# PSUM banks handed out by a table of expected holds instead of in turn, in a fused retention and RG-LRU kernel

### What does this kernel compute?

```python
# x (8, 8192, 1024) float32; one batch row per core; DEPTH = 1, CHUNK = 64, 4 retention heads
h = layer_norm(x, ln_in_g, ln_in_b)
proj = h @ w_in[layer]                     # 1024 -> 8192 columns
q, k, v, g_ret, x_lru, g_lru, m_ret, m_lru = jnp.split(proj, offsets, axis=-1)
qr = rotary(q.reshape(b, s, RET_HEADS, RET_QK_DIM))
kr = rotary(k.reshape(b, s, RET_HEADS, RET_QK_DIM))
ret = chunk_retention(qr, kr, v.reshape(b, s, RET_HEADS, RET_V_DIM))
ret = head_group_norm(ret, ret_gn_g[layer], ret_gn_b[layer]).astype(h.dtype)
ret_branch = (jax.nn.silu(g_ret) * ret) @ w_ret_proj[layer]
xc = causal_depthwise_conv(x_lru, conv_w[layer], conv_b[layer])
hl = rg_lru(xc, w_rg_a[layer], b_rg_a[layer], w_rg_x[layer], b_rg_x[layer], lru_lambda[layer])
lru_branch = (jax.nn.silu(g_lru) * hl) @ w_lru_proj[layer]
merged = (jax.nn.sigmoid(m_ret + b_merge[layer, 0]) * ret_branch
          + jax.nn.sigmoid(m_lru + b_merge[layer, 1]) * lru_branch)
y = merged @ w_out[layer]
h = layer_norm(DEEPNORM_ALPHA * h + y, ln_out_g[layer], ln_out_b[layer])
```

### What was edited?

Before, the n-th item took bank n mod 8. Now `Plan` keeps a rough clock while it lists the items: each item adds its length (`LENGTH`, 8 where nothing is given), the bank with the lowest time at which it is expected to be left is taken, and that time becomes the clock plus the hold of the item's kind, from `HELD`, for even and odd items apart. `before` is now the last item that had this bank. S still shares the bank of its T. The order of the items, their arithmetic, and all waits other than those of `bank_left` stay.

```diff
--- before.py
+++ after.py
@@ -39,6 +39,14 @@
     "PR": lambda c: [42 + 4 * c],
     "PL": lambda c: [43 + 4 * c],
 }
+
+
+
+
+LENGTH = {"TA": 2, "T": 1, "S": 1, "K": 1, "O": 2, "X": 2, "RA": 1, "RI": 1}
+HELD = {"TA": (20, 20), "QK": (12, 12), "V": (8, 8), "T": (30, 30), "K": (12, 12), "O": (23, 23), "G": (16, 16),
+        "X": (24, 24), "XL": (50, 64), "GL": (31, 26), "RA": (10, 19), "RI": (12, 21), "MR": (10, 62),
+        "ML": (18, 57), "PR": (26, 21), "PL": (25, 12), "F": (24, 20)}
 
 
 def order_of_items(n, put):
@@ -178,7 +186,10 @@
 
     def __init__(self, n):
         self.bank, self.before = {}, {}
-        nth, uses = [], []
+        uses = []
+        left = [0] * 8
+        last = [None] * 8
+        now = [0]
 
         def put(kind, t, i):
             key = (kind, t, i)
@@ -187,12 +198,16 @@
                     uses.append(((t, u), key))
             if kind in ("loadh", "loadx", "out"):
                 return
+            now[0] += LENGTH.get(kind, 8)
             if kind == "S":
                 self.bank[key] = self.bank[("T", t, i)]
                 return
-            self.bank[key] = len(nth) % 8
-            self.before[key] = nth[len(nth) - 8] if len(nth) >= 8 else None
-            nth.append(key)
+            b = min(range(8), key=lambda j: left[j])
+            now[0] = max(now[0], left[b])
+            left[b] = now[0] + HELD[kind][i % 2]
+            self.bank[key] = b
+            self.before[key] = last[b]
+            last[b] = key
 
         order_of_items(n, put)
         self.first, end = [], {}
```

### Where does the old version spend its time?

The page is one execution under the profiler, slowest core; times in us unless marked ns, Lnnn a source line. Parts: engine busy times, 40 slices in busy tenths (PEclk is TensorE's granted clock), DMA queues, the critical chain, the costliest instruction groups (busy, mean ns, idle before and its releaser), DMA issues.

```text
span 3004.7 us, 50520 instructions; the slowest of 8 cores (2994.4 to 3004.7 us)
## 1 busy us (share of the span) xinstructions
PE 2592.2 (86%) x12801; PEld 1266.6 (42%) x13056; DVE 1980.9 (66%) x3853; ACT 1624.3 (54%) x2625; POOL 1101.3 (37%) x1181
## 2 busy tenths in 40 slices
PE   0246898998989999898989989898989989899997
PEld 0013444444544444454444445444444435444443
DVE  1163667676676767676776767777686776767563
ACT  0152655646465665647465573746556474656641
POOL 1032344334343333333434434343333333433341
PEclk9767999999999999999999999999999999999998
DMA  9979354555645455554656455564545556454542
GB/s 142 154 155 197 123 186 154 184 170 156 203 143 183 157 190 164 165 186 152 185 158 197 150 175 175 155 198 146 190 151 178 169 158 207 130 172 158 156 142 99
DMA packets 233300, 497.07 MB, mean 165 GB/s; under 512 B 25280, under 2 KB 25408, under 8 KB 233024
## 3 DMA queue, kind: packets, MB, share of 16 engines
q1 hardware_dynamic: 222336, 472.34, 49.8%
q0 software_dynamic: 10688, 21.50, 6.0%
HBM read 448.12 MB, written 85.98 MB: 178 GB/s over the span
## 4 chain that ended last, share of the span: by engine, by line
PE 42%; issue 19%; DVE 17%; ACT 10%; DMA 6%; POOL 3%; SPq 2%; DVEq 1%; ACTq 0%; POOLq 0%
PE pb L397 21%; PE pb L417 11%; PE pb L496 5%; DMA hscr<-xa 5%; ACT wkB L577 2%; POOL retT L1045 2%; DVE wkA L804 2%; DVE wkB L796 2%; ACT wkB L568 2%; DVE wkA L775 1%; ACT L577 1%; ACT wkB L579 1%; DVE ob L888 1%; ACT hT L509 1%; ACT wkB L583 1%
## 5 line engine op out<-in xcount | busy, mean ns | idle before, releaser
L397 PE MATMUL pb<-hT,ring 128*128 128x512 bf16 x4991 | 1176.6, 385 | 10.8 <-issue 2.4
L397 PEld LDWEIGHTS pb<-hT,ring 128*128 128x128 bf16 x5120 | 506.0, 99 | 602.6 <-issue 60.9
L417 PE MATMUL pb<-ring,hT 128*128 128x512 bf16 x2000 | 468.0, 382 | 19.1 <-DMA ring<-wscr 16.7
L1009 POOL TENSOR_TENSOR wkB<-wkB,wkA 128x512 f32<-128x512 f32 x128 | 175.4, 1389 | 575.1 <-DVE wkB L796 575.1
L397 PE MATMUL pb<-lruT,ring 128*128 128x512 bf16 x995 | 266.0, 410 | 104.1 <-DVE wkA L788 102.6
L792 DVE SCALAR_TENSOR_TENSOR wkA<-wkA 128x512 f32<-128x512 f32 x128 | 91.6, 716 | 331.4 <-ACT wkA L572 331.3
L417 PEld LDWEIGHTS pb<-ring,hT 128*128 128x128 bf16 x2048 | 198.7, 98 | 226.0 <-issue 21.9
L397 PE MATMUL pb<-retT,ring 128*128 128x512 bf16 x1006 | 240.7, 379 | 23.9 <-POOL retT L1045 12.4
L496 PE MATMUL pb<-wout_sb,mrg 128*128 128x512 bf16 x994 | 233.7, 381 | 3.9 <-POOL mrg L1024 2.3
L1029 POOL TENSOR_TENSOR qk<-wkA 128x512 bf16<-128x512 f32 x128 | 161.6, 1269 | 191.4 <-DVE wkA L836 191.1
L546 ACT CAST wkA<-wkA 128x512 bf16<-128x512 f32 x128 | 79.1, 618 | 243.4 <-DVE wkA L788 243.4
(11 more groups left out here) (99 smaller groups left out, 4271.0 us busy)
## 6 DMA issues: line engine op xcount, KB each, us to landing
ring<-wscr SPq DMA_DIRECT2D x1152, 256.0 KB, 3.1
xa<-x SPq DMA_DIRECT2D x64, 512.0 KB, 3.9
hscr<-xa SPq DMA_DIRECT2D x64, 512.0 KB, 4.6
rot<-rot SPq DMA_DIRECT2D x128, 256.0 KB, 3.6
ob<-hscr SPq DMA_DIRECT2D x64, 512.0 KB, 4.3
out<-ob SPq DMA_DIRECT2D x64, 512.0 KB, 3.1
wscr<-wpack POOLq DMA_DIRECT2D x18, 1024.0 KB, 51.4
wout_sb<-wout POOLq DMA_DIRECT2D x1, 2048.0 KB, 42.8
```

What stands on the lines that cost most here:

```text
L397: o = e.matmul(b[:], w[0][:, kc * 128:(kc + 1) * 128], rhs(kc), start=kc == 0, stop=kc == 7)
L417: o = e.matmul(b[:], hT[t % 3][:, kc, s * 128:(s + 1) * 128], w[kc // 2][:, (kc % 2) * 512:(kc % 2) * 512 + 512], start=kc == 0, stop=kc == 7)
L1009: e.tensor_tensor(ta[c % 2], ta[c % 2], ti[c % 2], ALU.mult).then_inc(g_u, 1)
```

### How fast was the old version?

| what | value |
|---|---|
| median of 3 runs (lowest to highest) | 3005.08 us (3004.71 to 3006.07) |
| the profiled execution: time, span of its slowest core | 3006.46 us, 3004.7 us |
| spans of the 8 cores | 2994.4 to 3004.7 us |
| mean granted TensorE clock of the profiled core | 0.961 |
| busy: TensorE matmul, VectorE, ScalarE, GpSimd | 2592.2, 1980.9, 1624.3, 1101.3 us (86, 66, 54, 37%) |
| chain that ended last, by engine | PE 42%, issue 19%, DVE 17%, ACT 10%, DMA 6%, POOL 3% |

### What did the forecast say?

It took TensorE's waits for banks still holding an XL as partly on the path: 3.9 us a step, 62 us in 16 steps, plus 10 us of lead, so 3005 - 72 = 2933 us, range 2885 to 2982 us.

### Faster or slower?

Change in run time: -1.2%.

The changed kernel takes 2970.26 us against 3004.89 us before: ratio 0.9883, 95% interval 0.9865 to 0.9900. It is 35 us faster, 1.2%, where 72 us had been forecast.

What follows compares the result with a forecast made beforehand.

Steps and rivals of the forecast that it cites:

- Nearly all of the 113 us of waiting goes: TensorE's 59 waits for banks still holding an XL, 113.1 us, about 7 us in each of 16 steps, should nearly all go.
- At the turn to pass 1 only 1.5 us comes through: Turn to pass 1: of 2.94 us idle and 8 slow matmuls, about 1.5 us gained, as GpSimd's merge ends at 1563.29.
- The sum: Gains at the three turns between passes: 1.5 + 0.4 + 2.0 = 3.9 us a step, 62 us in 16 steps.
- At the turn to pass 2 there is 0.4 us: Turn to pass 2: ScalarE's tanh waits for the merge itself, so TensorE's 1.86 us gives about 0.4 us at once.
- At the turn to pass 3 all 2.0 us count: Turn to pass 3: TensorE idles 2.02 us, then runs almost gapless to the step's end, so all of it counts.
- TensorE's lead adds 10 us: TensorE keeps part of its lead from early turns as work done ahead; 10 us added in all for that.
- wrong holds: Items bound to late banks while others are free: 3 us a step beyond the gain, about 3055 us; slower: chance 0.10.

### Why the forecast had the right sign and twice the size

The main cause of the 35 us is the granted clock of TensorE, not the earlier start of its work in free banks. (A pass is one of the four rounds of the RG-LRU part in each step. XL, PR, PL, GL and TA are TensorE items: XL gives a convolution its input, TA are the input transposes.) In the kernel before, TensorE idled 2.0 to 2.9 us at the turns between passes of the RG-LRU part, because the next bank in turn still held a convolution's input. Its clock then fell to 0.50 for 3.41 us, on core 2 at the turn to pass 1 in 14 steps of 14 and at the turn to pass 3 in 11 of 14, and each fall made the way to ScalarE's next tanh of a gate product 1.52 us longer: 25 x 1.52 = 38 us, and the 14 steps became 38.2 us shorter. With the banks left as before and only throw-away matmuls in the idle time, the kernel took 2971.9 us against 2969.1 us for the change.

The forecast had the right sign because the idle time that it wanted gone was what the falls followed. It saw 8 matmuls take 3.56 us instead of about 1.9 at the turn to pass 1 and counted that, but it priced the idle time itself and did not name the clock, so that the sign came right by another mechanism than the one it gave.

**Nearly all of the 113 us of waiting goes.** Partly right. 31.7 us of it stayed: the table gives PR 3 and PR 5 the banks of XL 4 and XL 6, so each of them still waits about 1.03 us for a convolution. An XL is held about 15 us and longer in the changed kernel (medians of 14.8 to 18.2 us from the first matmul of XL 2 to 7 to the end of the convolution), while its table entries, 50 and 64 units, are 11 and 14 us at 0.216 us (an eighth of the 1.73 us of a full item). And 61.9 us of other bank waits came in its place.

**At the turn to pass 1 only 1.5 us comes through, since the merge is ready then.** The size is right: 20.44 to 18.92 us. The sum took the idle time and the slow matmuls together; the idle time alone cost nothing, for ScalarE would have waited for GpSimd's merge anyway. On the three cores where the clock did not fall at this turn in nine steps, the way took 18.9 us with the same 2.94 us of idle time.

**At the turn to pass 2 there is 0.4 us.** No row of the forecast gives this size, and it was 0.00 (24.64 and 24.65 us). ScalarE already waited for the merge there, and on core 2 the clock didn't fall.

**At the turn to pass 3 all 2.0 us count, as TensorE then runs without a gap to the end of the step.** This is the step that failed. A gapless TensorE was taken for the limit. But the way from the tanh of pass 3 to the first rotation is 19.7 us in every kernel of the study, whatever TensorE does, as the rotation waits for the RG-LRU's last blocks. The turn gave 1.52 us in the steps with a fall of the clock and nothing in the others, where TensorE stood idle for the same 2.02 us: 1.2 us on average. The sum was 3.9 us a step; measured it is 38.2 / 14 = 2.7 us. And it holds for 14 steps, not 16: in the last of the 16 the ways from tanh to tanh take 18.9 us at every turn in both kernels, and in the first none is shorter after the change, which is another 8 us of the forecast.

**TensorE's lead adds 10 us.** It added next to nothing: from the tanh of pass 3 to the first copy of a transposed chunk the way took 28.40 us before and 28.21 us after. What lead TensorE had at the end of the passes was stopped at the bank of TA 6: the table expects the bank of PR 6 to be left after 26 units (5.6 us), and it was held 12.15 us; the banks of two GL items had been left 3.0 and 2.5 us earlier. With that one hold set to 56 units the kernel took 2956.0 us, 13 us less. So a part of the forecast gain was really there and was lost by one entry of the table. The forecast named wrong holds as its risk, but only as one that turns the sign.

**What bounds this part of the kernel.** One pass takes 24.65 us because a loop closes in that time, which ends with GpSimd's merge and ScalarE's tanh, as the tanh writes into one of two buffers that the merge must have read. With four buffers in place of two for each of the two tanh gates a pass took 22.3 us and the kernel 2866 to 2878 us; with the same types but two buffers a pass took 24.5 us and the kernel 2967.7 us. The gain is nearly three times what the change of the banks gave. That the loop's other part is VectorE's convolution, scan and gate products fits the order of its program, but no run shows it.

Open: what decides whether the clock falls after such an idle time. In the 14 steps on all 8 cores of the kernel before it fell in none of 110 turns with 1.86 to 1.91 us of idle time, in 94 of 114 with 2.01 to 2.30 us and in 103 of 112 with 2.94 us. Where it did not fall at the turn to pass 1, the idle time at the turn to pass 2 was 2.02 us in place of 1.86 us, and there it fell each of the nine times. No run varied the length of the idle time by itself.

### What carries over to other kernels?

A wait of TensorE is worth what the engine that receives its product would gain, not its length: look whether that engine waits for TensorE or for something else at the same moment, and take the limit from the loop of engines that repeats. Before a bank wait is mended by a new order of the banks, read the granted clock right behind it; if it falls there, the fall may be the whole cost, and a few matmuls nobody reads recover it. A static table of holds must be checked item by item against the trace, as a greedy choice turns one short entry into a wait at a bank while others stand free, and mending one entry moves the choices behind it.

### What was not expected of the hardware?

Useless work made the kernel 1.1% faster: 24 matmuls more a step, 90.7 us of busy time in all, took the time from 3004.3 to 2971.9 us, because without them TensorE's clock went down to 1.2 GHz for 3.41 us about twice a step. Over the 8 cores idle times of 1.86 to 1.91 us were never followed by a fall in the steps looked at (110 cases), those of 2.01 to 2.30 us in 94 cases of 114, and those of 2.94 us in 103 of 112; with idle times of 0.5 to 0.8 us there was no fall.
